# The first RMSNorm of a transformer block: its factor moved behind the X product, GpSimd given part of the work

### What is the reference?

```python
def rmsnorm(x, g):
    y = x * rsqrt(mean(x * x, axis=-1) + 1e-6)
    return y * g

h = rmsnorm(x, norm_mix_pre)
xr, yr, q, k, v, g_rnn, g_attn = split(h @ w_in)
xr = causal_depthwise_conv(xr, conv_w, conv_b)     # 4 taps over time, per feature
xr = rg_lru(xr, ...)                               # gates: products of xr with w_rg_a, w_rg_x
q = rope(q); k = rope(k)
...
```

### What does the change do?

VectorE and ScalarE form `r = x * norm_mix_pre` with its high and low part as x lands, and the X product runs on `r` in place of h. The factor 1/deviation multiplies each X unit after it has left PSUM. The sum of squares is taken by TensorE within the second pair of units; GpSimd squares x, and later makes h for Q (scale by the factor, by the weights, and subtract the rounded part), while ScalarE rounds it (`round_h_x`). The eviction of a unit, one reduction on VectorE before, becomes a copy on ScalarE (`x_lower`) and an addition on VectorE (`join_x_halves`). The taps of VectorE run one unit behind. The weights of the first two units are loaded between the halves of x.

```diff
+                if name == "X":
+                    for s in range(2):
+                        sp.dma_start(w_raw[:, s, :], dram["w_X"][s]).then_inc(w_landed[s], 16)
+                    load_x(2)
+                    load_x(3)
+                    sp.wait_ge(lo_ready, 4 + 3)
+                    load(name, 1, n // 2, subs)
+                    continue
...
-            pool.wait_ge(x_landed[3], 16)
+            for k in range(4):
+                own = slice(4 * k, 4 * k + 4)
+                pool.wait_ge(x_landed[k], 16)
+                pool.tensor_tensor(x_sq[:, own, :], x[:, own, :], x[:, own, :], ALU.mult).then_inc(sq_ready, 4)
...
+            def scaled_h(c):
+                pool.wait_ge(h_ready, c + 1)
+                pool.tensor_tensor(ht[:, c % 4, :], x[:, c, :], rstd2[:], ALU.mult).then_inc(ht_scaled, 1)
+
+            def gain_h(c):
+                pool.wait_ge(ht_scaled, c + 1)
+                pool.tensor_scalar(ht[:, c % 4, :], ht[:, c % 4, :], pcol("norm_mix_pre", c), None, ALU.mult)                    .then_inc(ht_ready, 1)
+
+            def lower_h(c):
+                pool.wait_ge(h_hi_ready, c + 1)
+                pool.tensor_tensor(h_lo[:, c, :], ht[:, c % 4, :], h_hi[:, c, :].bitcast(F32), ALU.subtract).then_inc(h_ready, 1)
+
+            pool.wait_ge(rstd_ready, 1)
+            scaled_h(0)
+            scaled_h(1)
+            gain_h(0)
+            for c in range(NC_D):
+                if c + 2 < NC_D:
+                    scaled_h(c + 2)
+                if c + 1 < NC_D:
+                    gain_h(c + 1)
+                lower_h(c)
...
 
-            sum_features(0)
+            def x_sums(i, s):
+                if isinstance(i, int) and s == 0:
+                    sum_features(0)
+
             pe.wait_ge(hi_ready, 1)
-            keep_busy(10, w_hi[:, 0, 0:P], w_hi[:, 0, 0:2 * S])
-            product("X", 16, h2, ready=(h_ready, 4), joint=True)
+            keep_busy(4, w_hi[:, 0, 0:P], w_hi[:, 0, 0:2 * S])
+            product("X", 16, r2, ready=(raw_lo, 0), mid=x_sums, joint=2)
...
+            def raw_high(c):
+                act.activation(r_hi[:, c, :], x[:, c, :], ACT.Identity, scale=pcol("norm_mix_pre", c)).then_inc(raw_hi, 1)
+
             act.preload_act_table(ACT.Sqrt)
-            for k in range(4):
+            act.wait_ge(par_landed, 16)
+            for k in range(2):
                 act.wait_ge(x_landed[k], 16)
-                own = slice(4 * k, 4 * k + 4)
-                act.activation(x_sq[:, own, :], x[:, own, :], ACT.Square).then_inc(sq_ready, 4)
+                for c in range(4 * k, 4 * k + 4):
+                    raw_high(c)
+            for hf in range(2):
+                for s in range(2):
+                    act.wait_ge(w_landed[s], 16)
+                    act.activation(w_hi[:, 2 * s + hf, :], w_raw[:, s, hf * HALF * P:(hf + 1) * HALF * P], ACT.Copy)\
+                        .then_inc(hi_ready, 1)
+            for k in range(2, 4):
+                act.wait_ge(x_landed[k], 16)
+                for c in range(4 * k, 4 * k + 4):
+                    raw_high(c)
             n_sq[0] += NC_D
-            unit_hi(0, 0, SUB)
-            deviation()
-            unit_hi(0, 1, SUB)
-            act.wait_ge(par_landed, 16)
-            round_h("norm_mix_pre")
-            act.wait_ge(lam_exp_in, 1)
-            act.activation(lam[:, 2, :], lam[:, 1, :], ACT.Exp).then_inc(lam_exp, 1)
-
...
+            def x_lower(c, s):
+                act.wait_ge(half_done, units_done(U0["X"] + c))
+                act.wait_ge(xr_ready, c + 1)
+                act.activation(tmp[s][:, 3:3 + S], PS[:, s, S:2 * S], ACT.Copy).then_inc(x_low, 1)
+
+            def tap(c, s):
+                act.wait_ge(x_scaled, c + 1)
+                act.activation(tmp[2 + s][:, 0:S], tmp[s][:, 3:3 + S], ACT.Identity, scale=pcol("conv_w", 4 * c + 3),
+                               bias=pcol("conv_b", c)).then_inc(tap_ready, 1)
+
+            def round_h_x(c, slot):
+                act.wait_ge(ht_ready, c + 1)
+                act.activation(h_hi[:, c, :], ht[:, slot, :], ACT.Copy).then_inc(h_hi_ready, 1)
+
             def body(i, first=False, last=False):
                 for s in range(2):
                     c, pair = 2 * i + s, U0["X"] // 2 + i
+                    more = not last or s == 0
+                    if not first:
+                        x_lower(c, s)
+                        if more:
+                            half_hi(pair + 1, s, 0, SUB)
+                    tap(c, s)
+                    if more and (not first or s):
+                        half_hi(pair + 1, s, 1, SUB)
                     if not first or s:
                         conv_hi(c - 1)
-                    if not last or s == 0:
-                        half_hi(pair + 1, s, 0, SUB)
-                    act.wait_ge(acc_free, 2 + T0["X"] + c + 1)
-                    act.wait_ge(xr_ready, c + 1)
-                    act.activation(tmp[2 + s][:, 0:S], tmp[s][:, 3:3 + S], ACT.Identity, scale=pcol("conv_w", 4 * c + 3),
-                                   bias=pcol("conv_b", c)).then_inc(tap_ready, 1)
-                    if not last or s == 0:
-                        half_hi(pair + 1, s, 1, SUB)
+                    round_h_x(c, 2 * (i % 2) + s)
+
+            half_hi(1, 0, 0, SUB)
+            x_lower(0, 0)
+            half_hi(1, 0, 1, SUB)
+            x_lower(1, 1)
+            half_hi(1, 1, 0, SUB)
+            deviation()
+            act.wait_ge(lam_exp_in, 1)
+            act.activation(lam[:, 2, :], lam[:, 1, :], ACT.Exp).then_inc(lam_exp, 1)
             body(0, first=True)
-            with act.Fori(1, 7) as i:
+            for i in range(1, 7):
                 body(i)
...
+            def raw_lower(c):
+                dve.wait_ge(raw_hi, c + 1)
+                stt(r_lo[:, c, :], x[:, c, :], pcol("norm_mix_pre", c), r_hi[:, c, :].bitcast(F32),
+                    ALU.mult, ALU.subtract).then_inc(raw_lo, 1)
+
+            def first_weights(s, hf):
+                dve.wait_ge(hi_ready, 2 * hf + s + 1)
+                tt(w_lo[:, 2 * s + hf, :], w_raw[:, s, hf * HALF * P:(hf + 1) * HALF * P],
+                   w_hi[:, 2 * s + hf, :].bitcast(F32), ALU.subtract).then_inc(lo_ready, 1)
+
+            for c in range(8):
+                raw_lower(c)
+            first_weights(0, 0)
...
-            def merge_x(c, s):
-                dve.wait_ge(half_done, units_done(U0["X"] + c))
-                merge(tmp[s][:, 3:3 + S], s).then_inc(acc_free, 1)
-
-            def body(i, first=False, last=False):
-                if first:
-                    merge_x(0, 0)
-                    merge_x(1, 1)
+            def join_x_halves(c, s):
+                dve.wait_ge(x_low, c + 1)
+                pad = tmp[s][:, 3:3 + S]
+                return tt(pad, PS[:, s, 0:S], pad, ALU.add)
+
+            def scale_x(c, s):
+                pad = tmp[s][:, 3:3 + S]
+                tt(pad, pad, rstd2[:], ALU.mult).then_inc(x_scaled, 1)
+
+            def conv_w(c, k):
+                return pcol("conv_w", 4 * c + k)
+
+            def body(i, last=False):
                 for s in range(2):
                     c, pair = 2 * i + s, U0["X"] // 2 + i
-                    pad, t2 = tmp[s], tmp[2 + s][:, 0:S]
-                    w = [pcol("conv_w", 4 * c + k) for k in range(3)]
-                    if not first:
-                        merge_x(c, s)
-                    if not last or s == 0:
+                    pad, t2 = tmp[1 - s], tmp[3 - s][:, 0:S]
+                    more = not last or s == 0
+                    join_x_halves(c, s).then_inc(acc_free, 1)
+                    dve.wait_ge(tap_ready, c)
+                    tap2 = link.mark(stt(t2, pad[:, 2:2 + S], conv_w(c - 1, 2), t2, ALU.mult, ALU.add))
+                    if more:
                         half_lo(pair + 1, s, 0, SUB)
-                    dve.wait_ge(tap_ready, c + 1)
-                    tap2 = link.mark(stt(t2, pad[:, 2:2 + S], w[2], t2, ALU.mult, ALU.add))
-                    if not first or s:
-                        conv_lo(c - 1)
+                    dve.wait_ge(acc_free, 2 + T0["X"] + c + 1)
+                    scale_x(c, s)
                     link.wait(tap2)
-                    tap1 = link.mark(stt(t2, pad[:, 1:1 + S], w[1], t2, ALU.mult, ALU.add))
-                    if not last or s == 0:
+                    tap1 = link.mark(stt(t2, pad[:, 1:1 + S], conv_w(c - 1, 1), t2, ALU.mult, ALU.add))
+                    conv_lo(c - 2)
+                    if more:
                         half_lo(pair + 1, s, 1, SUB)
                     link.wait(tap1)
-                    stt(xr[:, c, :], pad[:, 0:S], w[0], t2, ALU.mult, ALU.add).then_inc(xr_ready, 1)
-
-            link.begin(0, 4)
-            body(0, first=True)
+                    stt(xr[:, c - 1, :], pad[:, 0:S], conv_w(c - 1, 0), t2, ALU.mult, ALU.add).then_inc(xr_ready, 1)
+
+            join_x_halves(0, 0).then_inc(acc_free, 1)
+            half_lo(1, 0, 0, SUB)
```

(108 more changed lines are left out.)

### What does the profiler show before the change?

One profiled execution on the slowest core, in us unless ns is written; L12 is line 12 of the kernel. 1 busy time (PEld: TensorE's weight loads), 2 busy tenths in 40 slices (PEclk: granted clock), 3 DMA queues, 4 the chain that ended last, 5 costly groups with the idle time before them and its releaser, 6 DMA issues.

```text
span 2828.7 us, 50381 instructions
## 1 busy us (share of the span) xinstructions
PE 2759.5 (98%) x16433; PEld 2408.3 (85%) x16433; DVE 1949.4 (69%) x3013; ACT 1337.7 (47%) x2135; POOL 109.7 (4%) x206
## 2 busy tenths in 40 slices
PE   7999999999999999999999999999999999999998
PEld 6888888888887888888888789788888888888887
DVE  7878867766657775457755654855788885688855
ACT  5655555554444443334444444644554444444443
POOL 0000000000010000000000010100110000000000
PEclk9999999999999999999999999999999999999999
DMA  4454544444553556666654454354445555555554
GB/s 177 173 178 178 183 162 149 150 176 178 188 192 128 187 184 223 212 200 206 213 193 184 157 185 152 139 174 145 161 164 184 187 173 196 196 183 188 184 174 162
DMA packets 83197, 503.33 MB, mean 178 GB/s; under 512 B 9686, under 2 KB 17926, under 8 KB 31516
## 3 DMA queue, kind: packets, MB, share of 16 engines
q1 hardware_dynamic: 79868, 491.04, 49.4%
q0 software_dynamic: 3120, 11.14, 1.5%
q10 hardware_dynamic: 144, 0.30, 0.0%
HBM read 500.29 MB, written 10.55 MB: 181 GB/s over the span
## 4 chain that ended last, share of the span: by engine, by line
PE 59%; DVE 5%; issue 3%; ACT 2%; DVEq 0%; ACTq 0%
PE PS L568 33%; PE PS L572 17%; ACT w L1128 1%; PE PS L688 1%; PE PS L689 1%; PE PS L690 1%; PE PS L583 1%; DVE tmp L1716 1%; DVE w L1705 1%; PE PS L585 1%; PE PS L584 1%; DVE tmp L2149 0%; DVE tmp L2148 0%; PE PS L878 0%; PE PS L600 0%
## 5 line engine op out<-in xcount | busy, mean ns | idle before, releaser
L1705 DVE TENSOR_TENSOR w<-w_raw,w 128x1024 fp32r<-128x1024 f32 (+1 forms) x964 | 1099.9, 1173 | 422.5 <-ACT w L1128 420.9
L1128 ACT ACTIVATE w<-w_raw 128x1024 fp32r<-128x1024 f32 (+1 forms) x964 | 941.8, 1010 | 388.0 <-PE PS L572 232.3
L568 PE MATMUL PS<-h,w 128*128 128x512 f32 x3008 | 768.1, 397 | 6.0 <-ACT gates L1240 1.8
L568 PEld LDWEIGHTS PS<-h,w 128*128 128x128 f32 x3008 | 540.8, 189 | 121.7 <-issue 17.4
L568 PE MATMUL PS<-u,w 128*128 128x512 f32 x1728 | 442.1, 394 | 5.2 <-ACT w L1128 5.2
L572 PEld LDWEIGHTS PS<-h,w 128*128 128x128 f32 x3008 | 410.8, 190 | 30.3
L572 PE MATMUL PS<-h,w 128*128 128x256 f32 x3008 | 419.3, 282 | 0.0
L568 PEld LDWEIGHTS PS<-u,w 128*128 128x128 f32 x1728 | 309.0, 190 | 58.5 <-ACT w L1128 5.8
L568 PE MATMUL PS<-f,w 128*128 128x512 f32 x1408 | 354.1, 393 | 4.0 <-DVE x L2390 4.0
L568 PEld LDWEIGHTS PS<-f,w 128*128 128x128 f32 x1408 | 254.0, 189 | 49.7 <-DVE x L2390 4.2
L572 PEld LDWEIGHTS PS<-u,w 128*128 128x128 f32 x1728 | 241.4, 190 | 21.1
(11 more groups left out here) (326 smaller groups left out, 2608.6 us busy)
## 6 DMA issues: line engine op xcount, KB each, us to landing
w_raw<-in_w_FU SPq DMA_DIRECT2D x88, 1024.0 KB, 4.7
w_raw<-in_w_UP SPq DMA_DIRECT2D x64, 1024.0 KB, 4.8
w_raw<-in_w_DN SPq DMA_DIRECT2D x64, 1024.0 KB, 4.8
w_raw<-in_w_FD SPq DMA_DIRECT2D x64, 704.0 KB, 4.1
w_raw<-in_w_G SPq DMA_DIRECT2D x32, 1024.0 KB, 4.7
w_raw<-in_w_Q SPq DMA_DIRECT2D x18, 1024.0 KB, 4.7
w_raw<-in_w_X SPq DMA_DIRECT2D x16, 1024.0 KB, 4.8
w_raw<-in_w_Y SPq DMA_DIRECT2D x16, 1024.0 KB, 4.7
```

Of the source, the lines that this page charges most:

```text
L568: pe.matmul(PS[:, bank, :], w_hi[:, 2 * s + hf, k * P:(k + 1) * P], rhs[:, k0 + k].rearrange("p a b -> p (a b)"), start=start and k == 0, ...
L1128: act.activation(w_hi[:, 2 * s + hf, 0:n * P], w_raw[:, s, off * P:(off + n) * P], ACT.Copy)\
L1705: tt(w_lo[:, slot, 0:n * P], w_raw[:, s, off * P:(off + n) * P], w_hi[:, slot, 0:n * P].bitcast(F32), ALU.subtract).then_inc(lo_ready, 1)
```

### How fast was the old version?

| | |
|---|---|
| time, median of 3 | 2830.33 us (2827.31 to 2831.86) |
| the profiled execution | 2830.53 us, span 2828.7 us |
| TensorE matmul busy | 2759.5 us, 98% of the span |
| VectorE busy | 1949.4 us, 69% |
| ScalarE busy | 1337.7 us, 47% |
| GpSimd busy | 109.7 us, 4% |
| granted TensorE clock, mean | 0.993 |

### What was predicted before the run?

TensorE was taken as the limit overall, but in X first the norm, then, after the change, the ScalarE and VectorE queues. Terms -6.5 + 17.5 + 1 = +12 us gave 2841 us, 8 in 10 between 2828 and 2850.

### What happened to the run time?

Slower: a run takes 0.88% more time than it did.

| | before | after |
|---|---|---|
| time, median | 2830.57 us (2827.31 to 2831.86) | 2853.97 us (2853.06 to 2855.11) |
| ratio | | 1.0088, 95% interval 1.0076 to 1.01 |
| the profiled execution | 2830.53 us, span 2828.7 us | 2854.76 us, span 2853.0 us |
| TensorE matmul busy | 2759.5 us, 98% | 2765.7 us, 97% |
| VectorE busy | 1949.4 us, 69% | 1958.3 us, 69% |

The change costs 23.4 us. The busy times say little of it: GpSimd has 69 us of new work, and the other engines 6 to 9 us each. First the opening after the change, rows of GpSimd (POOL), VectorE (DVE), ScalarE (ACT), TensorE (PE) and the load queue (SPq).

A forecast was written before the change was run, and what follows sets the result against it.

The forecast's parts named there:

- The ring: X loop: ScalarE and VectorE steps in series, about 6.9 us a unit against 5.46, costing about 17.5 us over thirteen units.
- The opening: Start of X: some 6.5 us of gain left, with the third unit joined at an estimated 40 us, before 46.69.
- The tail: End of X: the convolution, one unit later, adds some 1 us before the gates' second weights.
- The way to the other side: In X, queues overlap better and TensorE keeps its pace: about 2823 us; faster by over 0.2% had chance 0.16.

### Why was the prediction right in its cause and wrong in its size?

The prediction was 2841 us, 2828 to 2850; measured were 2853.97 us, against 2830.57 us before. The direction was right.

**The main cause.** The change closes a ring through the in-order queues of ScalarE and VectorE: both halves of the next weights are rounded by one and subtracted by the other, the unit is scaled, tapped, split, and only after VectorE's last tap of the unit before, which stands behind the second subtraction, may ScalarE split that one and copy the low half of the next. A unit of X takes 7.10 us from join to join against 5.46 us from merge to merge, 21.4 us over 13 units, of the 23.4 us. It is shown by undoing it: with VectorE's last tap moved ahead of the second subtraction, and the same work on every engine, a unit took 5.71 us and the kernel 2833.92 us, so 20.05 us came back, 18.1 of it in these 13 units by the two traces.

**The ring's size.** The prediction summed the ring as about 6.9 us from rows of before and priced it at 13 x 1.35 = 17.5 us. The steps that it lists add to 6.99 us, and 6.9 less 5.46 is 1.44 and not 1.35. What rows of before cannot hold is GpSimd at work beside VectorE: the first subtraction in the ring takes 1.54 us and not 1.23. With GpSimd's work on h left out, the unit took 6.81 us, which is the ring without that stretch; that this lies just 1.35 us above 5.46 is luck. GpSimd was thus some 4 us of the loss in X and not its main cause.

**The opening, the step that failed.** The prediction kept 6.5 us of gain: the first pair of units done at 26 us, the factor 1/deviation at 32 us, the third unit joined (its two PSUM halves added) at 40 us. Measured were 27.4, 37.7 and 46.99 us, the last 0.3 us later than the third merge before. Most of the miss lies between the pair and the factor: 10.3 us where 6 were forecast. What was missed is that the end of the pair was not what the next step waited for. GpSimd's squares stretched VectorE's steps beside them (2.92 us where 1.22 is usual, 4.04 us for two that take 2.35), which put off the request for the next weights to 20.29 us; and the small loads that GpSimd issues behind its squares shared the DMA engines with it, so that 1 MB took 8.2 us to be at hand and not 4.8. ScalarE then waited 10.38 us for it, and the copy of the first finished unit stood behind that wait in its queue. TensorE, idle for 2.92 us meanwhile, came back at a granted clock of 0.58 in the profiled execution: eight matmuls took 3.37 us.

With the squares back on ScalarE the factor came 6.7 us after the pair and the third join at 43.02 us; with the small loads issued later the join came at 44.61 us. Not all of that is the weights. With only VectorE's last tap moved, the opening has the same steps, the clock did not fall at 30 us (eight matmuls in 2.11 us), and the join came at 45.32 us. So some 1.7 us of the miss are the clock of the one execution profiled, and the late weights are worth some 2.3 us (45.32 against 43.02). The rest is 1.4 us at the pair and, behind the factor, 9.3 us where 8 were forecast: GpSimd's first chunk of h holds ScalarE for 1.78 us, which was foreseen, and GpSimd stretches VectorE's steps beside it, which was not. Without GpSimd's work on h the join came at 40.29 us. All these sizes are differences of single executions.

The Trainium skill, "SBUF — State Buffer", section "Who interferes with whom", says that a VectorE instruction with two SBUF inputs contends with a GpSimd instruction that reads SBUF, and that the one which issues later blocks. The rows agree: the subtraction at 90.66 us, which has two SBUF inputs, started while GpSimd's product was under way (90.19 to 91.12 us) and took 1.54 us and not 1.23; GpSimd's multiplication by the gain, started at 91.10 us beside that subtraction, took 2.14 us and not 0.93 and so ended 1.04 us after it. It was not used in the prediction.

**The tail.** One microsecond was forecast for the convolution that runs one unit later; from the last join to the second half of the first unit of Q it was 1.5 us more than before. To the first half it was 3.0 us more; in that half TensorE ran at a granted clock of 0.61 in the kernel before and at 1.00 in the changed one, so 1.5 us of the 3.0 are hidden by the clock. What the 3.0 us are made of was not tried.

**The sum.** The forecast terms were -6.5, 17.5 and 1; measured were 0.3, 21.4 and 1.5. Of the 11.2 us of error 6.8 are the opening's and 3.9 the ring's. (The forecast terms give 2842.3 us over 2830.3, a little above the 2841 us that were named; without the ring's cost the opening's gain gives 2823.8 us, where 2823 stood.)

**The way to the other side,** that the queues overlap better and TensorE keeps its pace, did not occur, but it was close by: it takes only the moved tap to bring TensorE back to 20.00 us busy in the 20 us from 60 to 80, where the change had left 17.02. Even then the kernel is 3.5 us slower than before (ratio 1.0018, interval 1.0008 to 1.0027): the unit keeps 0.25 us over that of before. No run tests why, but the trace shows part of it: TensorE has no idle time there, yet a unit takes it 5.75 us (84.25 to 90.00 us) against 5.58 us before. The weights of one half are rounded at 89.95 us, just ahead of TensorE's start on them at 90.00 us, and its eight wide matmuls then take 2.11 us and not 2.00.

### What carries over to other kernels?

Where two in-order engines hand work to each other more than once per tile, follow the waits around to where they started and sum the steps, start to start: if that sum is above the time of the engine that should be the limit, it is the period, however idle each engine looks. Then look for an instruction that others wait for and that stands behind one nobody waits for soon; here moving it cost nothing. When work is taken off the start of a kernel, ask of each in-order queue what the next step now waits for, the loads above all, before the gain is counted.

### What did the runs show of the hardware that was not expected?

- GpSimd and VectorE slow each other down, and which one pays depends on who starts first. Beside GpSimd's squares a VectorE step of 128x1024 took 2.91 us, alone 1.22; GpSimd's square of that size took 1.89 us at first and 5.52 us for the two that ran beside VectorE. The rows fit a wait for the rest of the other's step: the square started at 15.99 us ended 1.75 us after VectorE's sum of squares (17.11 us), and the weight step started at 17.03 us ended 1.08 us after that square (18.86 us). In the run without GpSimd's h, with the same squares, the two weight steps took 2.35 us, while GpSimd took 8.17 us for two squares and four later steps of VectorE 4.94 us where 1.66 is usual.
- GpSimd's multiplication by a column of weights took 0.91 to 0.93 us for 128x256 where VectorE left it alone, more than its two-input product (0.72 us).
- Three small loads from GpSimd's queue, 272 KB together, held a 1 MB load back by 3.4 us (8.2 against 4.8). From 18 to 29 us their 0.28 MB took 21.5% of the time of the 16 DMA engines, and 2.01 MB of weights 47.2%.
- After 7.46 us without work TensorE's first gate matmuls took 0.41 us, and 0.28 us some 3 us later; the granted clock was 0.50 (1.2 GHz) from 140.3 to 143.2 us and 1.00 (2.4 GHz) from 143.6 us on. The same fall shows at 30 us, after 2.92 us without work: 0.58 on the mean of 30.3 to 33.4 us. Idle time alone did not decide it: after 1.96 us without work the clock was 0.57 on the mean of 21 to 25 us in the run with the tap moved, and after 1.92 us it was 1.00 there in the run with the small loads later.
